# Powers of the state matrix on VectorE, two U tiles in one pass over the slabs, token rows in two buffers

## The chip, the cores and the metric

The kernel runs on all 8 cores of one Trainium2 chip. Each core has TensorE (matmuls, PE in the profile), VectorE (DVE), ScalarE (ACT), GpSimd (POOL) and SyncE (SP), which here only issues transfers. The cores work side by side on the same weights and different tokens and don't talk to each other. The metric is the device time in microseconds of the slowest core, taken as a median of runs; lower is better.

## What is computed

One inference step of a trunk layer with D = 1024, for 512 prompt tokens and 64 sample tokens. Cut to what matters here:

```
h = rmsnorm(x) ;  z = h @ w_in                       # -> u | q | k | v | gate_s | gate_a
abar = exp(dt*a) ;  bbar = (abar - 1)/a * b          # complex, 64 groups x 64 states
s[t] = abar * s[t-1] + bbar @ u[t]                   # the S5 scan
y_ssm = Re(c @ s) ; GLU ; att = banded attention(q, k, v)
x = x + rmsnorm((sigmoid(g_s)*(y_ssm @ p_ssm) + sigmoid(g_a)*(att @ p_att)) @ w_out)
x = x + cross_attention ;  x = x + squared-ReLU MLP
```

A core owns 64 prompt tokens and 8 sample tokens (72, "own"). What it needs of the scan's past it computes itself from the tokens ahead of its own, with a table of the powers abar^0 to abar^127.

## The kernel before, in words

**Weights** come as 164 slabs of 128x1024 f32 (512 KB) through a ring of 12 buffers (`raw`), in the order U (8), V (2), K (2), Q (8), GS (8), GA (8) and so on. A slab is used as two 16-bit halves: the high one is a view of the f32 words, the low one is made in place by one subtraction. Some slabs' low halves are made by VectorE (L799, `lows` in its program), the others by GpSimd (L406): U, V, K and the even Q slabs belong to VectorE, the odd Q slabs, GS and GA to GpSimd. SyncE waits for `slab_done` of the slab that had the buffer before it issues the next, so the Q slabs are loaded as U's last tile frees its buffers, GS0 to GS3 when V and K are done, GS4 and later behind the Q tiles.

**Tokens** come in five tiles: own (OWN_T, 72), E0_T, MIX_T (the sample's 64 and 64 prompt tokens), E1_T, E2_T. They are staged as features in two buffers (`x_stage`), ScalarE multiplies by the gain and makes the high half (`gain`, L506, L487), VectorE the low half (`norm_low`, L824, which raises `h_low`). The root of the mean square of a token comes from the same tokens as rows: ScalarE's own queue loads them into the one buffer `rows` (`load_rows`, L490), `row_norm` squares and sums them (L495, L498) and issues the next load behind its square, and VectorE inverts the root (`row_root_inverse`, L815). There are six such row loads.

**U tiles** (`u_tile`, L1262): for a token tile TensorE runs over the 8 U slabs, six matmuls of 512 columns for each. The order is OWN, E0, MIX, E1, E2. Between the slabs of E0 stand the turns of bbar (L1281) and the first of U's own (L1293), between those of MIX the second and sixteen small products `bu` (L1305), three per slab from the third on. ScalarE copies all of them out (`bu_out` into `own_s`). E2 waits for `h_low` 5, V for `u_cp` 4, K and Q for the tiles ahead.

**Powers**: GpSimd doubles the table (`powers`, L435 to L438 and the squares L441 to L445) for widths 1, 2, 4 to 64 from `trig_ready` 2 on, copies the small table `a_sub` between (L420, L421), and makes its low halves after that. The powers are first read by TensorE's turns after the attention scores; `a_sub` is read by VectorE's carried steps.

**VectorE's order** by hand: discretisation, low halves of U with `norm_low` and row roots between, bbar (L883 to L888), `norm_low` of MIX and E1, low halves of V and K, then (waiting for all sixteen `bu`) the local steps of the scan `local(1)` to `local(7)` (three dependent operations each, L902, L904, L906) with `norm_low(E2_T)`, the last row roots, own_n (L930) and oL (L936) between them, K's evacuation (L942), Q0's low half, seven dependent carried steps (L912 to L920), the low halves of Q2, Q4 and Q6, and the scores.

Of the kernel before, what the change touches and what calls it, by code (L numbers as in the profile page):

```python
# [22 lines left out]
ACT = mybir.ActivationFunctionType  # L23
# [110 lines left out]
def build(nc, a):  # L134
    ctx = ExitStack()
    with ctx:
# [36 lines left out]
        x_stage = [x0, x1_]  # L173
        B0 = o
# [76 lines left out]
        def sem(name):  # L251
# [11 lines left out]
        rows_loaded, row_root_ready, rr_ready, rr_ps, rr_b_ready, on_ready = map(sem, (  # L263
            "rows_loaded", "row_root_ready", "rr_ready", "rr_ps", "rr_b_ready", "on_ready"))
        (const_ready, o_ready, sq_ready, ss_ps, root_ready, h_full, h_high, h_low, u_ps, u_cp, dt_ready, angle_ready, trig_ready, tabs_clear, c_part_ready,
         bbar_ready, c_ready, b_ready, bt_ps, bt_cp, ut_ps, ut_cp, bu_ps, bu_cp, p_ready, turn_ps, turn_cp, m_ps, m_read, m_sum, own_done, smp_done, fixed, sub_powers,
# [3 lines left out]
             "p_ready", "turn_ps", "turn_cp", "m_ps", "m_read", "m_sum", "own_done", "smp_done", "fixed", "sub_powers", "ch_ready", "hp_ready", "inject_ready", "y_ps"))  # L270
# [49 lines left out]
        def _(sp):  # L320
# [5 lines left out]
            def tokens(n):  # L326
                if n >= 2:
                    sp.wait_ge(h_low, n - 1)
                src = a["x_own"] if n == OWN_T else a["x_tiles"][n - 1]
                sp.dma_start(x_stage[n % 2][:, :, 0:COLS[n]], src).then_inc(x_loaded[n], 16)  # L330
# [3 lines left out]
            tokens(0)  # L334
            slab(0)
            slab(1)
            tokens(1)
            for t in range(2, 8):
                slab(t)
                if t == 3:  # L340
                    sp.dma_start(c_raw[:], a["ssm_c"]).then_inc(bc_loaded, 16)
                    sp.dma_start(b_raw[:], a["ssm_b"]).then_inc(bc_loaded, 16)
# [8 lines left out]
            tokens(3)  # L351
            tokens(4)
# [47 lines left out]
        def _(pool):  # L400
# [9 lines left out]
            g.memset(powers[:, 0, :, 0:1], 1.0)  # L410
            seq(g.memset(powers[:, 1, :, 0:1], 0.0))
# [3 lines left out]


            def sub_tables():
                pool.wait_ge(bu_cp, 2 * KT)
                for part, c in ((0, 0), (1, 1)):
                    g.tensor_copy(a_sub[:, :, part], powers[:, c, :, 1:SUB + 1].rearrange("p r t -> p t r"))  # L420
                g.tensor_scalar(a_sub[:, :, 2], powers[:, 1, :, 1:SUB + 1].rearrange("p r t -> p t r"), -1.0, None,  # L421
                                ALU.mult).then_inc(sub_powers, 1)

            pool.wait_ge(trig_ready, 2)
            w = 1
            while w < P:
                if w == P // 2:
                    sub_tables()
                some = min(PAIRS, 512 // w)
                for r0 in range(0, PAIRS, some):  # L430
                    r = slice(r0, r0 + some)
                    sh = [P, 2, some, w]
                    cr, ci = (a_pow[:, c, r].unsqueeze(1).unsqueeze(3).broadcast_to(sh) for c in range(2))
# [13 lines left out]
                if w < P:  # L447
                    seq(last)
                else:
                    last.then_inc(p_ready, 1)  # L450
# [1265 lines left out]
```

## Time and profile before

| | us |
|---|---|
| median of 3 runs (512.3 to 513.73) | 512.59 |
| the profiled execution | 515.34 |
| its span on the slowest core (7) | 513.2 |
| spans of the other cores | 496.7 to 509.4 |
| busy on that core: TensorE | 376.5 (73%) |
| VectorE | 371.8 (72%) |
| GpSimd | 299.0 (58%) |
| ScalarE | 149.6 (29%) |

The rest of the execution's time, 2.1 us, lies around the span. Busy times are sums over the span, over stages with different limits; times in the rows below are microseconds from the start of the span on core 7. An operation's line can be that of a helper, as L799 and L406 for all low halves. A bracket behind a row gives the idle time of its engine before it and what ended that.

### The profile page before, as it was taken

The numbers are of one execution on the slowest core, as the hardware profiler recorded it, in microseconds if no ns is written. First come the engines' busy times: TensorE is split into PE (matmuls) and PEld (weight loads), VectorE is DVE, ScalarE is ACT, GpSimd is POOL, SyncE is SP. The second block draws the span as 40 slices with busy tenths as digits, with TensorE's granted clock in tenths as the row PEclk, the third lists the DMA queues.
The fourth block names the chain that finished last, engine by engine and source line by source line (L and its number), as shares of the span: only waits on it lengthen the run. The fifth ranks groups of instructions, "written<-read, shape, count | busy, mean of one in ns | idle before, by whom it ended". The sixth has DMA issues, their size and how long they took to land.

```text
span 513.2 us, 12605 instructions; the slowest of 8 cores (496.7 to 513.2 us)
## 1 busy us (share of the span) xinstructions
PE 376.5 (73%) x5458; PEld 297.8 (58%) x5458; DVE 371.8 (72%) x537; ACT 149.6 (29%) x411; POOL 299.0 (58%) x172
## 2 busy tenths in 40 slices
PE   0798899691255975699998747599997619656995
PEld 0344554271254653466997746499447619656995
DVE  4591527399955599888828698969761798999972
ACT  5748564310012623141204221123202314331000
POOL 5799959999637105908241565443295353435980
PEclk9989799987559679695899788899998858896898
DMA  8993005932237245120559999994997998998000
GB/s 223 334 308 91 0 1 147 292 133 82 83 90 239 85 125 163 42 83 0 152 222 274 321 338 335 336 344 139 324 342 274 318 352 269 327 338 330 3 5 24
DMA packets 29402, 101.18 MB, mean 197 GB/s; under 512 B 4572, under 2 KB 5468, under 8 KB 28836
## 3 DMA queue, kind: packets, MB, share of 16 engines
q1 hardware_dynamic: 28544, 97.47, 57.9%
q10 hardware_dynamic: 804, 2.92, 1.9%
q8 instruction: 43, 0.70, 0.6%
q14 instruction: 11, 0.09, 0.1%
HBM read 97.12 MB, written 3.25 MB: 196 GB/s over the span
## 4 chain that ended last, share of the span: by engine, by line
PE 52%; DVE 28%; issue 7%; DMA 6%; ACT 5%; SPq 1%; DVEq 0%; ACTq 0%
PE ps L1217 26%; PE ps L1262 5%; DVE raw L799 5%; PE ps L1539 4%; DMA raw<-in_slabs 3%; DMA rows<-in_x_rows 3%; PE ps L1466 2%; DVE pp L902 2%; PE ps L1403 2%; DVE mem_x L809 2%; PE ps L1305 2%; PE ps L1552 2%; DVE own_s L904 2%; DVE pp L915 1%; DVE pp L912 1%
## 5 line engine op out<-in xcount | busy, mean ns | idle before, releaser
L406 POOL TENSOR_TENSOR raw<-raw 128x1024 f16<-128x1024 f32 x72 | 188.9, 2638 | 141.2 <-DMA raw<-in_slabs 141.2
L799 DVE TENSOR_TENSOR raw<-raw 128x1024 f16<-128x1024 f32 x92 | 128.7, 1457 | 5.5 <-DMA raw<-in_slabs 5.4
L1262 PE MATMUL ps<-raw,hH 128*128 128x512 f16 (+3 forms) x160 | 55.3, 414 | 16.1 <-DVE raw L799 16.1
L1217 PE MATMUL ps<-oH,raw 128*128 128x72 f16 x384 | 28.6, 223 | 26.0 <-DVE raw L799 26.0
L1217 PE MATMUL ps<-xH,raw 128*128 128x72 f16 x640 | 36.6, 208 | 11.5 <-issue 5.8
L1217 PEld LDWEIGHTS ps<-oH,raw 128*128 128x128 bf16 (+1 forms) x384 | 26.4, 117 | 28.0 <-issue 27.3
L1217 PEld LDWEIGHTS ps<-xH,raw 128*128 128x128 bf16 (+1 forms) x640 | 35.9, 106 | 11.2 <-DVE xL L1157 6.1
L1217 PE MATMUL ps<-fH,raw 128*128 128x72 bf16 x512 | 37.9, 206 | 4.6 <-DVE fL L1185 3.1
L1217 PEld LDWEIGHTS ps<-fH,raw 128*128 128x128 bf16 (+1 forms) x512 | 37.4, 105 | 4.9 <-DVE fL L1185 3.2
L1217 PE MATMUL ps<-xL,raw 128*128 128x72 f16 x320 | 36.3, 208 | 5.1 <-issue 5.1
L1262 PEld LDWEIGHTS ps<-raw,hH 128*128 128x128 f16 (+1 forms) x160 | 16.9, 106 | 38.4 <-issue 16.6
L1217 PE MATMUL ps<-fL,raw 128*128 128x72 f16 x512 | 37.9, 206 | 0.0
L1217 PEld LDWEIGHTS ps<-fL,raw 128*128 128x128 bf16 (+1 forms) x512 | 37.5, 105 | 0.0
L1217 PEld LDWEIGHTS ps<-xL,raw 128*128 128x128 bf16 x320 | 33.4, 106 | 6.3 <-issue 6.3
L1262 PE MATMUL ps<-raw,hL 128*128 128x512 bf16 (+1 forms) x80 | 33.1, 414 | 0.0
L1403 PE MATMUL ps<-u_tok,turned 128*64 128x80 f32 x256 | 19.5, 282 | 15.4 <-DVE mb L995 14.0
L1217 PE MATMUL ps<-oL,raw 128*128 128x72 f16 x192 | 27.2, 223 | 0.0
L902 DVE TENSOR_TENSOR pp<-a_step,own_s 128x1152 f32<-128x1152 f32 x7 | 16.3, 2323 | 15.0 <-ACT own_s L487 14.9
L1403 PEld LDWEIGHTS ps<-u_tok,turned 128*64 128x64 f32 x256 | 13.6, 164 | 22.7 <-issue 20.1
L1217 PE MATMUL ps<-mmH,raw 128*128 128x256 f16 x128 | 23.0, 284 | 5.0 <-DVE raw L799 5.0
L436 POOL TENSOR_TENSOR p_tmp<-powers,a_pow 128x1024 f32<-128x1024 f32 (+4 forms) x11 | 24.4, 2216 | 0.0
L435 POOL TENSOR_TENSOR powers<-powers,a_pow 128x1024 f32<-128x1024 f32 (+4 forms) x11 | 19.6, 1778 | 7.9 <-DVE disc L864 7.2
(299 smaller groups left out, 1007.9 us busy)
## 6 DMA issues: line engine op xcount, KB each, us to landing
raw<-in_slabs SPq DMA_DIRECT2D x164, 512.0 KB, 10.6
rows<-in_x_rows ACTq DMA_DIRECT2D x5, 512.0 KB
x_stage<-in_x_tiles SPq DMA_DIRECT2D x4, 512.0 KB, 11.1
mem_x<-in_mem_tiles SPq DMA_DIRECT2D x2, 512.0 KB, 6.7
smk<-in_mem_k SPq DMA_DIRECT2D x1, 1024.0 KB, 13.1
smv<-in_mem_v SPq DMA_DIRECT2D x1, 1024.0 KB, 16.1
out_mem_k_new<-mkT SPq DMA_DIRECT2D x1, 1024.0 KB, 4.5
out_mem_v_new<-mv SPq DMA_DIRECT2D x1, 1024.0 KB, 5.5
```

Source lines behind the costliest of these rows:

```text
L406: g.tensor_tensor(low(t), raw[SLOT[t]][:], high(t), ALU.subtract).then_inc(low_pool, 1)
L435: g.tensor_tensor(powers[:, :, r, w:2 * w], powers[:, :, r, 0:w], cr, ALU.mult)
L436: seq(g.tensor_tensor(t_, powers[:, :, r, 0:w], ci, ALU.mult))
L799: v.tensor_tensor(low(t), raw[SLOT[t]][:], high(t), ALU.subtract).then_inc(low_dve, 1)
L809: last = v.scalar_tensor_tensor(x[:, k, 0:c], x[:, k, 0:c], vecs[:, gain, k:k + 1], rroot[:, 0:c], ALU.mult, ALU.mult)
L902: seq(v.tensor_tensor(pp[:], a_step[:].rearrange("p i c r -> p i (c r)").unsqueeze(2).broadcast_to(wide), by_block[:, :, j - 1].unsqueeze( ...
L904: seq(v.tensor_tensor(by_block[:, :, j], by_block[:, :, j], pp[:, 0], ALU.add))
L1217: last = mm(out, w[:, c], x[:, k0 + k], start=(start and k == 0 and p == 0), stop=(stop and k == KT - 1 and p == len(parts) - 1))
L1262: last = mm(out[:, half], x[:, k], w[:, c], start=(k == 0 and p == 0), stop=(k == KT - 1 and p == 2))
L1305: last = mm(ps[:, 6 + x % 2, c * 2 * OWN:(c + 1) * 2 * OWN], b_turn[:, m, c], uT_pad[:, m, j:j + 2, :].rearrange("p j t -> p (j t)"), star ...
L1403: last = mm(ps[64 * gi:64 * gi + 64, 6 + r // 2 % 2, o_:o_ + SLOTS * 16], turned[r % 3][:, c, 64 * gi:64 * gi + 64], u_tok[:, :, ch], star ...
L1539: last = mm(ps[:, 2 * m + half, :], x[:, k, m * P:(m + 1) * P], w[:, c], start=(k == 0 and p == 0), stop=(k == KT - 1 and p == 2))
```

## The change

1. The doubling of the powers moves from GpSimd to VectorE, as does `a_sub`. Widths 1, 2, 4 stand behind bbar, 8 behind `norm_low(MIX_T)`, 16 behind the mixed tile's row root, 32 behind `norm_low(E1_T)`, 64 behind own_n. V's and K's low halves, and all seven local steps, come after width 64.
2. U's own tile and E0 run over the slabs together; the turns of bbar and U and the sixteen `bu` (four per slab) all stand between the slabs of MIX.
3. Token rows come over SyncE's queue into two buffers, `rows` and the third slot of `u_tok`; `x_own` is loaded once, into its own place, and the own tile's gain reads it from there. bbar's and c's inputs come ahead of slabs 6 and 7. ScalarE's order changes with it: gain(E1) stands behind the fourth `bu_out`, the mixed row norm between the two turned halves of U, the copy oH ahead of u_out(E1).

```diff
@@ SyncE
-            tokens(0)
+            sp.dma_start(x_own[:], a["x_own"]).then_inc(x_loaded[OWN_T], 16)
             slab(0)
-            slab(1)
-            tokens(1)
-            for t in range(2, 8):
+            tokens(E0_T)
+            for t in range(1, 6):
                 slab(t)
...
+            by_rows(OWN_T)
+            sp.dma_start(c_raw[:], a["ssm_c"]).then_inc(bc_loaded, 16)
+            sp.dma_start(b_raw[:], a["ssm_b"]).then_inc(bc_loaded, 16)
+            slab(6)
+            slab(7)
+            by_rows(E0_T)
             sp.dma_start(ident[:], a["identity"]).then_inc(ident_loaded, 16)
             sp.dma_start(pick[:], a["pick"]).then_inc(pick_loaded, 16)
-            tokens(2)
-            sp.dma_start(x_own[:], a["x_own"]).then_inc(xres_loaded, 16)
+            tokens(MIX_T)
+            by_rows(MIX_T)
+            tokens(E1_T)
+            by_rows(E1_T)
             sp.dma_start(sinks[:], a["sinks"]).then_inc(sinks_loaded, 16)
             sp.dma_start(cv[:], a["win_v"]).then_inc(cache_loaded, 16)
             for t in range(8, RING):
                 slab(t)
-            tokens(3)
-            tokens(4)
+            tokens(E2_T)
+            by_rows(E2_T)
+            by_rows(KV_ROWS)
             sp.wait_ge(h_low, 5)
@@ SyncE, new
+            def by_rows(i):
+                if i >= 2:
+                    sp.wait_ge(row_root_ready, i - 1)
+                sp.dma_start(row_stage[i % 2][0:ROWS[i]], a["x_rows"][i, 0:ROWS[i]]).then_inc(rows_loaded[i % 2], 16)
@@ ScalarE
             act.wait_ge(tabs_clear, 2)
-            own_turned(0)
-            gain(E1_T)
-            u_out(E0_T)
-            own_turned(1)
+            for half in range(2):
...
+                if half == 0:
+                    row_norm(MIX_T)
...
             for x in range(2 * KT):
                 bu_out(x)
-            gain(E2_T)
+                if x == 3:
+                    gain(E1_T)
             u_out(MIX_T)
             key_diagonals()
+            gain(E2_T)
             row_norm(E1_T)
@@ VectorE
+            def double(w):
+
+                some = min(PAIRS, 512 // w)
+                for r0 in range(0, PAIRS, some):
...
+                    v.tensor_tensor(powers[:, :, r, w:2 * w], powers[:, :, r, 0:w], cr, ALU.mult)
+                    seq(v.tensor_tensor(t_, powers[:, :, r, 0:w], ci, ALU.mult))
+                    v.tensor_tensor(powers[:, 0, r, w:2 * w], powers[:, 0, r, w:2 * w], t_[:, 1], ALU.subtract)
+                    seq(v.tensor_tensor(powers[:, 1, r, w:2 * w], powers[:, 1, r, w:2 * w], t_[:, 0], ALU.add))
+                v.tensor_tensor(d(16), a_pow[:, 0], a_pow[:, 0], ALU.mult)
+                v.tensor_tensor(d(17), a_pow[:, 1], a_pow[:, 1], ALU.mult)
+                tt(d(18), a_pow[:, 0], a_pow[:, 1], ALU.mult)
+                v.tensor_tensor(a_pow[:, 0], d(16), d(17), ALU.subtract)
+                last = v.tensor_tensor(a_pow[:, 1], d(18), d(18), ALU.add)
...
             v.tensor_tensor(bbar[:, 1], t0, t1, ALU.add).then_inc(bbar_ready, 1)
+            row_root_inverse(E0_T)
+            for w in (1, 2, 4):
+                double(w)
             norm_low(MIX_T)
+            double(8)
             row_root_inverse(MIX_T)
+            double(16)
             norm_low(E1_T)
-
-
+            double(32)
+            norm_low(E2_T)
+            for i in (E1_T, E2_T, KV_ROWS):
+                row_root_inverse(i)
+            dve.wait_ge(rr_b_ready, 2)
+            dve.wait_ge(on_ready, 1)
+            v.tensor_tensor(own_n[:], own_n[:], rr_b[:, COL0[OWN_T]:COL0[OWN_T] + OWN].unsqueeze(1).broadcast_to([P, KT, OWN]),
+                            ALU.mult).then_inc(on_ready, 1)
+            double(64)
+            dve.wait_ge(o_ready, 1)
+            dve.wait_ge(on_ready, 2)
+            v.tensor_tensor(oL[:], own_n[:], oH[:], ALU.subtract).then_inc(o_ready, 1)
             lows(SLAB["Q", 0])
...
+            for j in range(1, SUB - 1):
+                seq(local(j))
             last = local(SUB - 1)
             last.then_inc(smp_done, 1)
...
+            for part, c in ((0, 0), (1, 1)):
+                v.tensor_copy(a_sub[:, :, part], powers[:, c, :, 1:SUB + 1].rearrange("p r t -> p t r"))
+            seq(v.tensor_scalar(a_sub[:, :, 2], powers[:, 1, :, 1:SUB + 1].rearrange("p r t -> p t r"), -1.0, None, ALU.mult))
@@ TensorE
-            u_tile(OWN_T)
+            for n, ks in ((OWN_T, [0, 1, 2]), (E0_T, [0]), (OWN_T, [3]), (E0_T, [1]), (OWN_T, [4]), (E0_T, [2]), (OWN_T, [5]), (E0_T, [3, 4]),
+                          (OWN_T, [6]), (E0_T, [5]), (OWN_T, [7]), (E0_T, [6, 7])):
+                u_tile(n, ks=ks)
...
             def with_mixed(k):
-                if k == 0:
-                    turn_own(1)
-                for x in range(3 * k - 6, min(3 * k - 3, 2 * KT)) if k >= 2 else ():
-                    bu(x)
+                if k < 2:
+                    turn_bbar(2 * k)
+                    turn_bbar(2 * k + 1)
+                elif k < 4:
+                    turn_own(k - 2)
+                else:
+                    for x in range(4 * k - 16, 4 * k - 12):
+                        bu(x)
```

## Rows read from the trace of the kernel before

**Rows 1.** The page: shares of the span in the chain that ended last

```profile
PE 52%; DVE 28%; issue 7%; DMA 6%; ACT 5%; SPq 1%; DVEq 0%; ACTq 0%
```

**Rows 2.** That chain in order of time: start us, us, what

```profile
42.86 1.35 PE ps L1262 x6
...
53.14 3.47 PE ps L1305 x12
...
81.28 5.82 DMA rows<-in_x_rows
...
88.30 8.21 DMA rows<-in_x_rows
...
144.92 1.30 DVE raw L799
```

**Rows 3.** Busy by stretch: length, PE, PEld, DVE, ACT, POOL, PEclk, DMA, GB/s

```profile
10.00:20.00 10.00, 7.21 (x21) 3.26 (x22) 7.79 (x21) 8.44 (x18) 4.33 (x8) 1.00 1.00 328
```

**Rows 4.** TensorE in time: start us, us, engine, line, operation, out<-in, count

```profile
12.79 0.61 PE L1262 MATMUL ps<-raw,hH 128*72 128x512 bf16 x1 [12.79 <-DVE raw L799]
...
45.91 0.39 PE L1262 MATMUL ps<-raw,hH 128*128 128x512 bf16 x1
...
95.97 0.39 PE L1262 MATMUL ps<-raw,hH 128*128 128x512 f16 x1
```

**Rows 5.** VectorE in order of time, 0 to 60 us

```profile
14.31 0.19 DVE L855 TENSOR_TENSOR a_pow<-disc 128x32 f32<-128x32 f32 x1
14.41 0.18 DVE L856 SCALAR_TENSOR_TENSOR a_pow<-disc 128x32 f32<-128x32 f32 x1
...
27.18 2.61 DVE L799 TENSOR_TENSOR raw<-raw 128x1024 f16<-128x1024 f32 x2
...
35.09 0.69 DVE L888 TENSOR_TENSOR bbar<-u_tok 128x512 f32<-128x512 f32 x1
...
52.26 6.73 DVE L799 TENSOR_TENSOR raw<-raw 128x1024 f16<-128x1024 f32 x4
```

**Rows 6.** ScalarE in order of time, same columns

```profile
50.95 1.62 ACT L487 ACTIVATE uT_pad<-ps 32x288 f32<-32x288 f32 x4
...
73.22 0.67 ACT L487 ACTIVATE own_s<-ps 128x288 f32<-128x288 f32 x1 [1.17 <-PE ps L1305]
73.69 2.40 ACT L506 ACTIVATE x_stage<-x_stage,vecs 128x128 f32<-128x128 f32 x8
...
81.67 0.29 ACT L498 ACTIVATE row_root<-row_sum,eps 128x1 f32<-128x1 f32 x1 [0.41 <-ACT rows L495]
...
98.32 2.06 ACT L607 ACTIVATE own_n<-x_own,vecs 128x72 f32<-128x72 f32 x8
```

**Rows 7.** VectorE in order of time, 95 to 150 us

```profile
98.12 2.08 DVE L902 TENSOR_TENSOR pp<-a_step,own_s 128x1152 f32<-128x1152 f32 x1
...
111.64 1.36 DVE L902 TENSOR_TENSOR pp<-a_step,own_s 128x1152 f32<-128x1152 f32 x1
113.03 0.76 DVE L904 TENSOR_TENSOR own_s<-own_s,pp 128x576 f32<-128x576 f32 x1
...
126.08 2.33 DVE L904 TENSOR_TENSOR own_s<-own_s,pp 128x576 f32<-128x576 f32 x1
...
139.29 0.22 DVE L918 TENSOR_TENSOR own_s<-own_s,pp 128x64 f32<-128x64 f32 x1
139.55 1.81 DVE L920 TENSOR_TENSOR own_s<-own_s,pp 128x64 f32<-128x64 f32 x1
...
144.92 3.81 DVE L799 TENSOR_TENSOR raw<-raw 128x1024 f16<-128x1024 f32 x3
```

**Rows 8.** GpSimd in order of time, same columns

```profile
41.58 1.93 POOL L435 TENSOR_TENSOR powers<-powers,a_pow 128x1024 f32<-128x1024 f32 x1
...
114.64 20.75 POOL L406 TENSOR_TENSOR raw<-raw 128x1024 f16<-128x1024 f32 x8
139.39 1.90 POOL L406 TENSOR_TENSOR raw<-raw 128x1024 f16<-128x1024 f32 x1 [4.00 <-DMA raw<-in_slabs]
```

More of the change, by code:

```diff
@@ L173, in build @@
         x_stage = [x0, x1_]
+        row_stage = [rows, u_tok[:, 2]]
         B0 = o
@@ L414, in _ @@
             g.memset(uT_pad[:], 0.0).then_inc(tabs_clear, 1)
[L417 to L433, printed above, removed]
-                    t_ = p_tmp[:, :, 0:some * w].rearrange("p c (r n) -> p c r n", n=w)
-                    g.tensor_tensor(powers[:, :, r, w:2 * w], powers[:, :, r, 0:w], cr, ALU.mult)
-                    seq(g.tensor_tensor(t_, powers[:, :, r, 0:w], ci, ALU.mult))
-                    g.tensor_tensor(powers[:, 0, r, w:2 * w], powers[:, 0, r, w:2 * w], t_[:, 1], ALU.subtract)
-                    seq(g.tensor_tensor(powers[:, 1, r, w:2 * w], powers[:, 1, r, w:2 * w], t_[:, 0], ALU.add))
-                d = lambda n: disc[:, n]
-                g.tensor_tensor(d(16), a_pow[:, 0], a_pow[:, 0], ALU.mult)
-                g.tensor_tensor(d(17), a_pow[:, 1], a_pow[:, 1], ALU.mult)
-                seq(g.tensor_tensor(d(18), a_pow[:, 0], a_pow[:, 1], ALU.mult))
-                g.tensor_tensor(a_pow[:, 0], d(16), d(17), ALU.subtract)
-                last = g.tensor_tensor(a_pow[:, 1], d(18), d(18), ALU.add)
-                w *= 2
[L447 to L450, printed above, removed]
             while todo[0] < SLAB["GA", 5]:
@@ L850, in _ @@
             lows(SLAB["U", 2])
+            v.memset(powers[:, 0, :, 0:1], 1.0)
+            v.memset(powers[:, 1, :, 0:1], 0.0)
             dve.wait_ge(trig_ready, 1)
@@ L865, in _ @@
             dve.wait_ge(trig_ready, 2)
-            lows(SLAB["U", 4])
-            row_root_inverse(OWN_T)
-            lows(SLAB["U", 6])
+            lows(SLAB["U", 3])
             norm_low(E0_T)
             lows(SLAB["U", KT - 1] + 1)
-            row_root_inverse(E0_T)
+            row_root_inverse(OWN_T)
+            def double(w):
+                some = min(PAIRS, 512 // w)
+                for r0 in range(0, PAIRS, some):
+                    r = slice(r0, r0 + some)
+                    sh = [P, 2, some, w]
+                    cr, ci = (a_pow[:, c, r].unsqueeze(1).unsqueeze(3).broadcast_to(sh) for c in range(2))
+                    t_ = p_tmp[:, :, 0:some * w].rearrange("p c (r n) -> p c r n", n=w)
+                    v.tensor_tensor(powers[:, :, r, w:2 * w], powers[:, :, r, 0:w], cr, ALU.mult)
[7 more added lines that the diff above has]
+                last = v.tensor_tensor(a_pow[:, 1], d(18), d(18), ALU.add)
+                if 2 * w < P:
+                    seq(last)
+                else:
+                    last.then_inc(p_ready, 1)
             v.tensor_tensor(d(13), d(12), ar, ALU.mult)
@@ L1246, in key_scales, with u_tile @@
                 last.then_inc(rr_ps, 1)
-            def u_tile(n, between=None):
-                pe.wait_ge(h_low, n + 1)
-                if n >= 2:
-                    pe.wait_ge(u_cp, n - 1)
+            def u_tile(n, between=None, ks=range(KT)):
+                if ks[0] == 0:
+                    pe.wait_ge(h_low, n + 1)
+                    if n >= 2:
+                        pe.wait_ge(u_cp, n - 1)
                 xh, xl = h_of(hH, n), h_of(hL, n)
                 out = u_bank(n, slice(0, COLS[n]))
-                for k in range(KT):
+                for k in ks:
                     if n == OWN_T:
```

73 lines of the change are left out of this document (19 added, 54 removed).

## The prediction

> **What bounds the kernel now.** I read the chain of work that ended last first. TensorE holds half of it and VectorE over a quarter [rows 1], so one engine's busy share says little, and the stretch that the change touches, from 0 to about 165 us, has to be read by itself. In the chain in order of time [rows 2] the U tiles run at 1.35 us for one slab and one token tile (six matmuls). They are followed by the small f32 products of b_turn and uT_pad from 53.14 us. Then two loads of token rows stand in the chain, 5.82 and 8.21 us, and behind them VectorE's own chain up to its low half of Q2 at 144.92. TensorE's rows [rows 4] show when it starts (12.79), when the mixed tile starts (45.91) and when U ends (95.97, plus 0.4). VectorE's rows of the later stretch [rows 7] are where the reader should look longest: the product at 98.12 opens the last five of the seven local steps of the scan, and from there to 144.92 VectorE is never idle. TensorE waits for it with V, K and the first Q slabs. So what matters is when VectorE enters that chain, how much work is in it, and how often something holds it up.
>
> **What holds it up.** The same product on the same shape takes 1.36 us at 111.64 and its follower 0.76 us at 113.03, but 2.33 us at 126.08; a 64-element add takes 0.22 us at 139.29 and 1.81 us a step later [rows 7]. The difference is 1.57 to 1.59 us both times. GpSimd runs a low half in exactly these moments: eight of them in 20.75 us (2.6 us each), and single ones of 1.90 us from 139.39 [rows 8]. I take 1.6 us of VectorE stall for each GpSimd operation of that size that falls into a chain of dependent VectorE operations. Independent ones in a row suffer less: four low halves took 6.73 us where three alone take 3.81 [rows 5, 7], so 1.7 us over for all four. The Trainium skill, "SBUF — State Buffer", section "SBUF: two separate sides", calls the pair of ports that these engines share an exclusive lock, held for the whole instruction. If each of the ten low halves counted below cost the whole 1.9 us, the sum would come out 3 us longer than mine; the rows show a little less, since VectorE's operation is issued when GpSimd's has already begun.
>
> **Part 1: U's own and first tile together, new order of loads.** E0's token rows, 0.52 MB that came over the other queue ahead of slab 7, now come behind it: at 328 GB/s [rows 3] that is 1.6 us, so the last low half of U ends near 28.2 instead of 29.8 [rows 5]. TensorE has 16 steps of 1.35 us from 12.8, two of them at half the clock (another 2.4 us), and ends near 37 instead of 45.9 [rows 2, 4]. The mixed tile then waits for its low half: VectorE needs 6.0 us from the last U slab to bbar (29.8 to 35.8 [rows 5]), then doubles 1, 2 and 4, then 1.25 us for the tile. Cost of doubling on VectorE, nowhere in the trace, from the nearest rows: 0.76 us for 576 elements is 1.2 to 1.25 us for 1024 and 0.69 for 512 [rows 5, 7]; a 32-element operation costs 0.10 us behind an independent one, and its own 0.19 with a gap of 0.03 behind one it needs [rows 5]. Widths 1, 2, 4, 8 are then 1.4, 1.6, 1.9, 2.8 us, width 16 is 4.4, width 32 8.2, width 64 15.7 (four rounds of 1.14+1.26+0.61+0.73, and 0.7 for the squares): 36 us in all. From below, GpSimd's own 1.93 us for 1024 [rows 8] halved would give 12 us for width 64; from above, GpSimd's time itself gives 26. I keep 15.7, since it is VectorE's own rate. The Trainium skill, "GPSIMD Engine Reference", section 4.1, puts two-input operations on VectorE because GpSimd is some 2 times slower; by that figure width 64 would cost about 13 us and the kernel would end 3 us earlier than I say. The mixed tile so starts near 40, 6 us sooner. But it now carries the turns of bbar and of U (some 2.8 us), and the sixteen bu products wait until five slabs are done, until ScalarE has turned both halves of U (copies of 1.6 us [rows 6] and a short one for each) with a row norm of some 1.5 us between them. First bu: 53.5, against 53.14. The gain of 6 us is gone again.
>
> **Part 2: bu to own_n.** Four bu products between slabs instead of three: 2.6 us a group, 3 slabs between; ScalarE's gain(E1), 2.4 us [rows 6] and 1.1 for its copy, behind the fourth copy stalls TensorE for some 2.3. Last copy near 71.9 instead of 73.9 [rows 6]. From there ScalarE needs 8.1 us to the root of E1's rows (73.9 to 82.0 [rows 6]), so 80. Now the load order pays: E2's rows have long arrived, the last rows are issued at 80 and land near 84 (the earlier loads took 5.8 and 8.2 us [rows 2] beside bias and slabs; they now go ahead of these). own_n is ready near 87.9 instead of 98.32+2.06 [rows 6]; before, VectorE filled the difference with a local step. Beginning of the chain that counts: 87.9 against 98.1, **minus 10.2 us**. On VectorE widths 8, 16 and 32 fit into its idle time ahead (it waits for row roots and gains anyway), so 20 of the 36 us cost nothing. If that cover were gone they would come on top.
>
> **Part 3: what VectorE has to do from there.** Added to the chain: width 64, 15.7; the four low halves of V and K, 5.1 (1.27 each [rows 7]), which stood in idle time before [rows 5]; local steps 1 and 2, 2 x 2.98 (1.36+0.76+0.76 and the gaps [rows 7]) = 6.0, which were done by 86; the three small copies of a_sub, 1.2, formerly GpSimd's. Sum **plus 28.0 us**. V and K on TensorE follow from about 113, but K's result is needed only after the local steps, so that wait costs nothing further; the ring slots of V and K come free later and so do GS0 to GS3.
>
> **Part 4: stalls.** Before, by the same prices, the work from 98.1 to the end of Q2's low half is 26.1 us (5 x 2.98, own_n and oL 0.76 each, K 0.35 twice, Q0 1.3, carried 28 x 0.23 = 6.4, Q2 1.27) and it took 48.1: 22.0 us of stalls. Ten low halves of GpSimd account for 16, its doublings for 6. After, GpSimd has nothing but its low halves: Q1, Q3, Q5, Q7 arrive from 90 on and fall into width 64, GS0 to GS3 come when V and K are done and fall into the local steps, GS4 and GS5 follow Q0 and Q1 as they do now, into the carried steps. Again ten, again 16. **Minus 6.0 us.**
>
> Sum: -10.2 + 28.0 - 6.0 = **+11.8 us**: Q2's low half ends near 158.0 instead of 146.2. Everything behind it hangs on it in the same way as now (Q, the scores, the turned powers, the sums), and the ring is full at that time in both, so nothing is fetched ahead; I let the shift stand in full. The profiled execution took 515.34 us (span 513.2, 2.1 around it), 2.75 above the median of the runs, 512.59. So 527.1 for a profile like it and 524.4 for the median.
>
> **Rivals.** (a) *GpSimd's low halves no longer hold VectorE up.* If all ten fall beside waits or independent operations, the 16 us go and the shift is -4.2: 508.4. It ends on the faster side. It decides as soon as fewer than three of the ten meet a chain. Against it: doubling has two waits for itself in each round of 3.7 us, and the low halves are due every 3 us at that time. For it: the four V and K halves lost only 1.7 us together. (b) *The entry comes sooner or the added work is smaller*: ScalarE's chain ends 3 us sooner, width 64 costs 13, two or three low halves find a gap: shift 2 to 8, about 518. (c) *The idle time isn't used*: width 16 waits behind the mixed tile's row root (ScalarE makes it between the two copies of U), and width 32 stands ahead of E2's low half. If either holds a U tile, TensorE, gain(E2) and own_n go with it, 5 to 8 us more: about 531. The change would then not do what its words say. (d) *No difference*: shift under 1.5 us, from (b) and half of (a) together, or because later stages wait for transfers anyway. Against it: the ring's transfers wait for slabs to be used, which shift too.
>
> **Chances.** Forecast (shift 8 to 16) 0.56, (b) 0.17, (c) 0.12, (a) 0.10, (d) 0.05. A difference of 0.3% (1.5 us) is about what a measurement of this kernel can tell from none. Faster 0.10, same 0.05, slower 0.85. The range goes from 514, which leaves out (a) and (d), to 532, which takes in most of (c): about 0.18 left out.
>
> **What would show it.** In the profile after: first bu product at 53 to 54; own_n's product on VectorE at 86 to 90; then width 64 for 20 to 24 us with GpSimd's low halves inside; V on TensorE only from about 113, after 15 to 20 us of idle time; a local step taking 3 us alone and more beside GpSimd; Q2's low half ending at 154 to 162; the scores 12 us later. Wrong would be: own_n far from 88 (parts 1 and 2), width 64 far from 16 us net (its price), operations of 1.2 us that stay 1.2 beside a low half (the stalls), or a shift at 158 that isn't there at the end (the last step).

## The result, and the profile after

| | before | after |
|---|---|---|
| median of 4 runs each, us | 513.13 (512.3 to 513.73) | 521.65 (518.91 to 522.92) |
| profiled execution, us | 515.34 | 522.92 |
| its span on the slowest core, us | 513.2 (core 7) | 521.1 (core 1) |
| mean of the eight spans, us | 504.3 | 513.1 |
| VectorE starts own_n's product, mean of the cores | 102.0 | 84.6 |
| VectorE starts the low halves of Q2, Q4, Q6, mean | 144.5 | 152.5 |
| VectorE starts the scores, mean | 159.3 | 166.7 |

The kernel is slower: 1.016 times the time before, 95% interval 1.012 to 1.020, or 8.5 us where 11.8 were forecast. Some executions have a lower granted clock on one die and take up to 4% longer; times and ratios below leave them out, and only the starts of e9 come from one (cores 4 and 5 at 0.83). The three lower rows of the table say where the loss is. own_n's product runs 17 us sooner than before. Before, it stood behind the third local step, which opened the chain at 96.1 (mean of the cores), so the entry to the chain moved by 11.5 us, from 96.1 to 84.6. Q2's low half comes 8.0 us later. What follows takes the same time as before: from Q2's low half to the end 359.8 us became 360.6 (means of the cores).

Page of the changed kernel: the busy lines, and the shares of the chain that ended last. They answer to [rows 1].

```profile
PE 371.8 (71%) x5458; PEld 294.6 (57%) x5458; DVE 397.9 (76%) x621; ACT 148.9 (29%) x411; POOL 209.8 (40%) x88
...
PE 42%; DVE 39%; issue 7%; ACT 6%; DMA 4%; SPq 1%; DVEq 0%; ACTq 0%
```

GpSimd lost 89 us of work, VectorE gained 26, and it is VectorE's share of the chain that rose, from 28% to 39%. VectorE gained less than the 36 us of the doubling: its busy time counts an operation that is held up in full, and before, GpSimd's doublings had held its operations up too.

TensorE and ScalarE on core 1 up to own_n, in order of time (start us, us, engine, line, operation, out<-in, count, idle time before and what ended it; as [rows 4] and [rows 6]):

```profile
38.49 0.40 PE L1254 MATMUL ps<-raw,hH 128*128 128x512 bf16 x1 [1.73 <-DVE hL L789]
...
50.36 1.22 PE L1299 MATMUL ps<-uT_pad,b_turn 128*128 128x144 f32 x8 [2.65 <-ACT uT L460]
...
108.59 0.37 PE L1334 MATMUL ps<-raw,hH 128*128 128x256 bf16 x1 [18.27 <-DVE raw L764]
```

```profile
54.71 2.40 ACT L474 ACTIVATE x_stage<-x_stage,vecs 128x128 f32<-128x128 f32 x8
...
67.34 1.17 ACT L460 ACTIVATE own_s<-ps 128x288 f32<-128x288 f32 x2 [0.35 <-PE ps L1299]
...
79.86 1.06 ACT L465 ACTIVATE u_tok<-u_tok 128x1024 f32<-128x1024 f32 x1 [2.28 <-DMA u_tok<-in_x_rows]
81.64 2.06 ACT L572 ACTIVATE own_n<-x_own,vecs 128x72 f32<-128x72 f32 x8
```

The mixed tile starts at 38.5, after TensorE has waited 1.7 us for its low half. The first bu product runs at 50.4, the last copy of bu ends at 68.5, and the last row load lands at 79.8, where ScalarE has waited 2.3 us for it. TensorE then has nothing for 18.3 us before V.

VectorE on core 1, same columns: its idle stretches up to own_n, then the chain to Q2's low half, as [rows 5, 7]:

```profile
25.36 1.36 DVE L764 TENSOR_TENSOR raw<-raw 128x1024 f16<-128x1024 f32 x1 [0.34 <-DMA raw<-in_slabs]
...
48.36 0.17 DVE L780 RECIPROCAL rr<-row_root 128x1 f32<-128x1 f32 x1 [7.17 <-ACT row_root L466]
...
58.30 1.23 DVE L789 TENSOR_TENSOR hL<-x_stage,hH 128x1024 f16<-128x1024 f32 x1 [5.23 <-ACT hH L460]
...
74.94 1.23 DVE L789 TENSOR_TENSOR hL<-x_stage,hH 128x1024 f16<-128x1024 f32 x1 [7.33 <-ACT hH L460]
...
83.81 0.76 DVE L891 TENSOR_TENSOR own_n<-own_n,rr_b 128x576 f32<-128x576 f32 x1 [2.28 <-ACT own_n L572]
84.48 1.22 DVE L846 TENSOR_TENSOR powers<-powers,a_pow 128x1024 f32<-128x1024 f32 x1
...
88.20 2.84 DVE L846 TENSOR_TENSOR powers<-powers,a_pow 128x1024 f32<-128x1024 f32 x1
90.96 1.21 DVE L847 TENSOR_TENSOR p_tmp<-powers,a_pow 128x1024 f32<-128x1024 f32 x1
92.21 2.26 DVE L848 TENSOR_TENSOR powers<-powers,p_tmp 128x512 f32<-128x512 f32 x1
94.40 0.68 DVE L849 TENSOR_TENSOR powers<-powers,p_tmp 128x512 f32<-128x512 f32 x1
95.11 2.82 DVE L846 TENSOR_TENSOR powers<-powers,a_pow 128x1024 f32<-128x1024 f32 x1
97.86 2.91 DVE L847 TENSOR_TENSOR p_tmp<-powers,a_pow 128x1024 f32<-128x1024 f32 x1
...
107.16 4.96 DVE L764 TENSOR_TENSOR raw<-raw 128x1024 f16<-128x1024 f32 x4
...
119.34 2.33 DVE L907 TENSOR_TENSOR own_s<-own_s,pp 128x576 f32<-128x576 f32 x1
...
146.17 1.80 DVE L923 TENSOR_TENSOR own_s<-own_s,pp 128x64 f32<-128x64 f32 x1
...
151.54 3.78 DVE L764 TENSOR_TENSOR raw<-raw 128x1024 f16<-128x1024 f32 x3
```

Widths 8, 16 and 32 (15.5 us) are done before 68, and VectorE still idles 7.2, 5.2, 7.3 and 2.3 us around them: they cost nothing. Widths 1, 2 and 4 (31.8 to 37.2) are not quite free. They stand ahead of the mixed tile's low half, for which TensorE waits; e4 below, where GpSimd makes them, starts that tile 1.4 us sooner (37.2 against 38.6, means). From 83.8 on there is no idle time until Q2's low half, as there was none from 98.1 before. Width 64 (84.5 to 106.5) takes 22.0 us, four of its operations 1.6 to 1.7 us longer than their like; of the local steps four operations are held up, of the carried steps two. GpSimd in the same time:

```profile
88.07 1.90 POOL L417 TENSOR_TENSOR raw<-raw 128x1024 f16<-128x1024 f32 x1 [80.05 <-DMA raw<-in_slabs]
90.97 2.96 POOL L417 TENSOR_TENSOR raw<-raw 128x1024 f16<-128x1024 f32 x1 [1.00 <-DMA raw<-in_slabs]
...
122.78 5.21 POOL L417 TENSOR_TENSOR raw<-raw 128x1024 f16<-128x1024 f32 x2 [1.71 <-DMA raw<-in_slabs]
...
149.01 1.90 POOL L417 TENSOR_TENSOR raw<-raw 128x1024 f16<-128x1024 f32 x1 [1.12 <-DMA raw<-in_slabs]
```

Four low halves stand in width 64, four in the local steps (the one at 118.36, the two here, one at 128.69), two in the carried steps: ten, and ten held-up operations.

### The profile page after: what moved, and what is told of

The parts are those of the page before. It is cut to its first block, busy times and chain, and to the rows that moved or that the text cites. A ratio compares the mean times of both kernels' runs of the same rounds, so it can differ in the third digit from the quotient of the medians.

```text
span 521.1 us, 12605 instructions; the slowest of 8 cores (506.4 to 521.1 us)
## 1 busy us (share of the span) xinstructions
PE 371.8 (71%) x5458; PEld 294.6 (57%) x5458; DVE 397.9 (76%) x621; ACT 148.9 (29%) x411; POOL 209.8 (40%) x88
## 4 chain that ended last, share of the span: by engine, by line
PE 42%; DVE 39%; issue 7%; ACT 6%; DMA 4%; SPq 1%; DVEq 0%; ACTq 0%
PE ps L1208 21%; DVE raw L764 8%; PE ps L1529 4%; DMA raw<-in_slabs 3%; DVE mem_x L774 2%; PE ps L1456 2%; PE ps L1393 2%; DVE own_s L907 2%; DVE fL L1176 2%; DVE pp L905 2%; PE ps L1542 2%; DVE powers L846 2%; DVE pp L918 1%; PE ps L1299 1%; DVE own_s L921 1%
## 5 line engine op out<-in xcount | busy, mean ns | idle before, releaser
L417 POOL TENSOR_TENSOR raw<-raw 128x1024 f16<-128x1024 f32 x72 | 191.4, 2669 | 254.4 <-DMA raw<-in_slabs 254.2
L1254 PE MATMUL ps<-raw,hH 128*128 128x512 bf16 (+3 forms) x160 | 53.2, 403 | 14.1 <-DVE raw L764 12.4
L1208 PE MATMUL ps<-fH,raw 128*128 128x72 bf16 x512 | 35.6, 202 | 4.3 <-DVE raw L764 4.3
L1208 PEld LDWEIGHTS ps<-fH,raw 128*128 128x128 bf16 (+1 forms) x512 | 35.3, 103 | 4.5 <-issue 4.5
L1254 PEld LDWEIGHTS ps<-raw,hH 128*128 128x128 f16 (+1 forms) x160 | 16.5, 103 | 35.0 <-issue 15.1
L1208 PE MATMUL ps<-fL,raw 128*128 128x72 f16 x512 | 35.6, 202 | 0.0
L1208 PEld LDWEIGHTS ps<-fL,raw 128*128 128x128 bf16 (+1 forms) x512 | 35.3, 103 | 0.0
L1208 PE MATMUL ps<-mmH,raw 128*128 128x256 f16 x128 | 25.4, 302 | 6.3 <-DVE raw L764 6.3
L1393 PE MATMUL ps<-u_tok,turned 128*64 128x80 f32 x256 | 19.0, 276 | 15.1 <-DVE mb L986 12.2
L1334 PE MATMUL ps<-raw,hH 128*64 128x256 bf16 (+3 forms) x48 | 9.9, 321 | 18.3 <-DVE raw L764 18.3
L1208 PEld LDWEIGHTS ps<-oL,raw 128*128 128x128 bf16 x192 | 22.2, 117 | 0.0
L1183 DVE TENSOR_TENSOR f<-relu 128x72 f32<-128x72 f32 x32 | 18.0, 562 | 5.1 <-ACT relu L582 2.0
```

Source lines behind the costliest of these rows:

```text
L417: g.tensor_tensor(low(t), raw[SLOT[t]][:], high(t), ALU.subtract).then_inc(low_pool, 1)
L1183: v.tensor_tensor(f[j % 2][:], relu[j % RELUS][:], relu[j % RELUS][:], ALU.mult).then_inc(f_ready, 1)
L1208: last = mm(out, w[:, c], x[:, k0 + k], start=(start and k == 0 and p == 0), stop=(stop and k == KT - 1 and p == len(parts) - 1))
L1254: last = mm(out[:, half], x[:, k], w[:, c], start=(k == 0 and p == 0), stop=(k == KT - 1 and p == 2))
L1393: last = mm(ps[64 * gi:64 * gi + 64, 6 + r // 2 % 2, o_:o_ + SLOTS * 16], turned[r % 3][:, c, 64 * gi:64 * gi + 64], u_tok[:, :, ch], star ...
```

## The experiments

Parts 1 to 3 are those of the change. Theory: the doubling moved to VectorE is what costs (width 64, V's and K's low halves and two local steps behind own_n), the other two parts gain, and ten low halves of GpSimd cost 1.6 us each wherever they meet VectorE's chain. Rivals: the loads and the U order cost; GpSimd's low halves cost little; the end isn't tied to this stretch. Starts below are means over the eight cores.

| | ratio to before (95%) | own_n | Q2's low half | scores |
|---|---|---|---|---|
| before | 1 | 102.0 | 144.5 | 159.3 |
| after | 1.016 (1.012 to 1.020) | 84.6 | 152.5 | 166.7 |
| e4 powers on GpSimd | 0.989 (0.979 to 0.998) | 89.5 | 137.9 | 152.6 |
| e5 powers only | 1.037 (1.026 to 1.047) | 96.8 | 163.5 | 177.9 |
| e2 low halves of zeros | 0.983 (0.977 to 0.989) | 84.9 | 136.6 | 151.1 |
| e3 no width 64 | 0.985 (0.980 to 0.990) | 84.4 | 137.4 | 151.7 |
| e1 V and K early | 1.005 (1.001 to 1.009) | 85.4 | 148.6 | 163.0 |
| e6 width 64 last | 1.016 (1.011 to 1.021) | 85.3 | 138.3 | 168.9 |
| e7 by need | 0.990 (0.985 to 0.994) | 85.9 | | 157.2 |
| e8 by need, split | 0.988 (0.983 to 0.993) | 84.9 | | 148.1 |
| e11 no gaps | 1.014 (1.010 to 1.018) | 85.1 | 151.8 | 166.1 |
| e9 VectorE's own low halves | 0.987 (0.982 to 0.993) | 84.9 | | 152.7 |
| e10 e7 and e9 | 0.980 (0.972 to 0.987) | 85.8 | | 151.4 |
| e12 e10, scores first | 0.973 (0.968 to 0.978) | 85.6 | | 130.8 |

**Undo part 1** (e4): the changed kernel with GpSimd's doubling and VectorE's old order.

```diff
+            pool.wait_ge(trig_ready, 2)
+            w = 1
+            while w < P:
+                if w == P // 2:
+                    sub_tables()
...
-            for w in (1, 2, 4):
-                double(w)
...
-            double(64)
+            seq(local(1))
+            seq(local(2))
+            norm_low(E2_T)
```

> The changed kernel with its first part alone undone: the powers and a_sub are GpSimd's again and VectorE has its old order from bbar on (V's and K's low halves behind norm_low(E1), the local steps interleaved with the last row roots, own_n and oL). The two U tiles in one pass and the token rows over SyncE's queue stay. Theory (the loss is the work added to VectorE's chain behind own_n, the other parts bring the entry forward): entry at about 84 as in the changed kernel; GpSimd's doublings then stall more of the local steps than before, so Q2's low half near 138 to 140, 6 to 8 us before the first kernel, about 507 us. Rival (the new order of loads or the paired U tiles costs the time): 515 us or more.

Measured 505.05 us. Parts 2 and 3 gain 1.1% by themselves. own_n is ready on ScalarE at 82.6, 1.9 us sooner than in the changed kernel (means); its product runs 5 us later, since in the old order it stands behind the third local step. So the loss is part 1's. VectorE and GpSimd of this kernel, core 1:

```profile
59.47 6.20 DVE L802 TENSOR_TENSOR raw<-raw 128x1024 f16<-128x1024 f32 x4
...
84.91 2.34 DVE L905 TENSOR_TENSOR own_s<-own_s,pp 128x576 f32<-128x576 f32 x1
87.28 1.73 DVE L907 TENSOR_TENSOR own_s<-own_s,pp 128x576 f32<-128x576 f32 x1
```

```profile
58.54 2.13 POOL L448 TENSOR_TENSOR powers<-powers,p_tmp 128x512 f32<-128x512 f32 x1
60.63 6.13 POOL L449 TENSOR_TENSOR powers<-powers,p_tmp 128x512 f32<-128x512 f32 x1
```

The stalls also go the other way: the doubling's add at L449, 1.28 us elsewhere, takes 6.13 beside VectorE's four low halves, which lose 1.2 us in all.

**Part 1 alone** (e5): the kernel before with VectorE's doubling, a_sub and order, its own loads and U order.

```diff
-            pool.wait_ge(trig_ready, 2)
-            w = 1
-            while w < P:
...
+            for w in (1, 2, 4):
+                double(w)
...
+            double(64)
```

> The first kernel with only the first part of the change: the powers and a_sub on VectorE, in the changed kernel's order from bbar on; loads, U tiles, ScalarE and TensorE as before. Theory: own_n's product stays where the row loads over ScalarE's queue put it, near 101, and from there VectorE's chain is as long as in the changed kernel, 69 us, so Q2's low half near 170 and about 535 us. Rival (the doublings fit the idle time, the loss is elsewhere): within 3 us of 513.

Measured 531.67 us. Part 1 alone costs 3.7%, and own_n's product is 5 us sooner than before, 12 us later than after. Its bill (19 us at Q2's low half) and that of e4 (-6.6) add up to 12.4, while both together give 8.0. The 4.4 us between lie behind own_n: from its product to Q2's low half e4 needs 48.4 us, the kernel before 42.5. A chain that begins sooner meets more of what GpSimd still has to double, as in e4's rows above; in the changed kernel that work is gone from GpSimd. The cores of the kernel before show the same: cores 1 and 4, which enter the chain first (92.8 and 93.0), need 50.5 us from there to Q2's low half, and core 3, the last (99.5), needs 46.0.

**GpSimd's ten low halves made quiet** (e2).

```diff
+                if t < SLAB["GS", 6]:
+                    g.memset(low(t), 0.0).then_inc(low_pool, 1)
+                    return
                 g.tensor_tensor(low(t), raw[SLOT[t]][:], high(t), ALU.subtract).then_inc(low_pool, 1)
```

> The changed kernel in which GpSimd writes zeros as the low halves of Q1, Q3, Q5, Q7 and GS0 to GS5 instead of subtracting: it reads nothing from SBUF for them. What is left out is the low part of these ten weight slabs. Theory (each of the ten costs VectorE's chain 1.6 us): no operation of the chain is stretched any more, 16 us gained, Q2's low half near 136.5 and about 505.6 us. Rival (the stretched operations are not GpSimd's doing, or TensorE waits for something else meanwhile): under 5 us gained.

Measured 504.28 us. Q2's low half comes 15.9 us sooner: ten times 1.6. Width 64 on VectorE, and GpSimd beside it, core 0:

```profile
88.50 0.68 DVE L852 TENSOR_TENSOR powers<-powers,p_tmp 128x512 f32<-128x512 f32 x1
89.22 1.22 DVE L849 TENSOR_TENSOR powers<-powers,a_pow 128x1024 f32<-128x1024 f32 x1
...
100.92 0.18 DVE L857 TENSOR_TENSOR a_pow<-disc 128x32 f32<-128x32 f32 x1
```

```profile
88.65 1.25 POOL L418 MEMSET raw<- 128x1024 f16 x1 [80.64 <-DMA raw<-in_slabs]
91.91 1.23 POOL L418 MEMSET raw<- 128x1024 f16 x1 [2.01 <-DMA raw<-in_slabs]
```

It runs from 85.5 to 101.0, 15.5 us, with no operation held up, though GpSimd writes at the same moments. So it isn't GpSimd's activity as such but its subtraction, which also reads, that holds VectorE up.

**Width 64 left out** (e3).

```diff
+            for c in range(2):
+                g.memset(powers[:, c, :, P // 2:], 0.0)
...
-            double(64)
+            v.tensor_tensor(d(16), a_pow[:, 0], a_pow[:, 0], ALU.mult).then_inc(p_ready, 1)
```

> The changed kernel without the doubling to width 64 (left out: the upper half of the table of powers is zero, so the terms of tokens 64 and more positions back are missing). Theory (width 64 is 15.5 us of work in the chain; the stalls stay, since the low halves of GpSimd then meet the local steps, but one or two may fall beside the independent low halves of V and K): 15.5 to 18 us gained, 504 to 506 us. Rival (it is covered by GpSimd's or TensorE's waits): under 5 us.

Measured 503.6 us, Q2's low half 15.1 us sooner, not the 22.0 that width 64 takes from start to end: its own work goes, the four low halves in it meet the next operations instead (ten operations held up on every core, as in the changed kernel).

**V's and K's low halves early** (e1).

```diff
             double(32)
+            lows(SLAB["Q", 0])
             norm_low(E2_T)
...
-            lows(SLAB["Q", 0])
```

> The changed kernel with one move: the four low halves of V and K stand behind width 32, in VectorE's idle time ahead of norm_low(E2), instead of behind width 64. Theory: they leave the chain, 4.9 us, and V starts on TensorE at about 91 instead of 108.6; Q2's low half near 148, about 516.8 us. Rival (V's and K's late start matters by itself, since the ring slots for GS0 to GS3 come free with them): more than 8 us gained. Rival (they were covered): no difference, 521.6.

Measured 515.65 us, 3.9 us sooner at Q2's low half: the four low halves (5.0 us) go into idle time. own_n's product is 0.8 us later, no more than it varies (84.4 to 85.3) among the kernels here that are the same up to it. V is done sooner, so four more of GpSimd's low halves now meet width 64, and eight of its operations are held up, none of the local steps: another place, the same ten.

**Width 64 behind Q's low halves** (e6).

```diff
-            double(64)
...
             lows(SLAB["GS", 0])
+            double(64)
```

> The changed kernel with one move: width 64 behind the low halves of Q2, Q4 and Q6, where VectorE waits 11 us for the scores. Theory: the local steps begin near 90 instead of 112; the ten stalls stay, most of them now in the local steps; Q2's low half near 136; width 64 then delays the scores by some 6 to 8 us beyond the wait it fills: scores near 157 instead of 166, about 512 us. Rival (its 15.5 us and its stalls go in full): 500 us.

Measured 519.71 us: a miss. Q2's low half did come 14.2 us sooner, but width 64 then took 27 us, and the scores stood behind it. VectorE and GpSimd, core 6:

```profile
142.72 1.22 DVE L846 TENSOR_TENSOR powers<-powers,a_pow 128x1024 f32<-128x1024 f32 x1
...
168.40 0.68 DVE L849 TENSOR_TENSOR powers<-powers,p_tmp 128x512 f32<-128x512 f32 x1
169.76 1.75 DVE L945 SCALAR_TENSOR_TENSOR scores<-ps,bias 128x1536 f32<-128x1536 f32 x1
```

```profile
146.72 18.10 POOL L417 TENSOR_TENSOR raw<-raw 128x1024 f16<-128x1024 f32 x7 [8.45 <-DMA raw<-in_slabs]
```

Q's slabs on TensorE free the ring, so low halves arrive one behind the other just there. What was left out of the expectation is that stalls follow TensorE's progress, not the clock.

**VectorE's order by need** (e7): V and K early, local steps as soon as bu is out, with own_n between them, then the carried steps and Q's low halves, the rest of width 32 and width 64 last. **The same with width 64 split around the scores** (e8).

```diff
-            double(32)
...
-            double(64)
...
             lows(SLAB["Q", 0])
+            double(32, 0, 1)
...
+            seq(local(1))
+            seq(local(2))
+            norm_low(E2_T)
...
             lows(SLAB["GS", 0])
+            double(32, 1)
+            double(64)
```

In e8 the last line is `double(64, 0, 2)`, and `double(64, 2)` stands behind negm.

> The changed kernel with VectorE's work in the order of need: V's and K's low halves and one round of width 32 behind norm_low(E1), the local steps as soon as the last bu is out (68) with the row roots, own_n and oL between them, then a_sub, the carried steps and the low halves of Q0, Q2, Q4, Q6 with K's evacuation between, and only then the rest of width 32 and width 64. Theory (VectorE's order was the bound, and TensorE's V and K, 91 to 107, is next): Q2's low half near 106, the powers ready and the scores read near 131, the end near 487 us. Rival (later stages take the gain back, waiting for transfers): 495 to 505 us.

> As the run by need, with the last two of the four rounds of width 64 behind the scores' operations instead of ahead of them. Theory: the scores are read near 121, the powers are ready near 136, and TensorE's turns, which wait for both, begin at about the same time as in the other: within 2 us of it.

Measured 506.42 and 505.9 us: e7 a gain, but a miss by 19 us. GpSimd on core 2:

```profile
98.94 11.81 POOL L417 TENSOR_TENSOR raw<-raw 128x1024 f16<-128x1024 f32 x5 [1.50 <-DMA raw<-in_slabs]
...
132.72 15.89 POOL L417 TENSOR_TENSOR raw<-raw 128x1024 f16<-128x1024 f32 x6 [0.59 <-DMA raw<-in_slabs]
```

With V, K and Q done sooner, seventeen low halves meet VectorE's chain before the scores instead of ten. In e8 the scores start 9 us sooner than in e7 and the kernel ends as e7 does: the turns of the powers behind the scores need the table, and wait for it.

**No gaps in width 64** (e11): a second temporary, so that two products of the next eight groups stand between a product and the sum that needs it; the last squares cut to one. The question is whether GpSimd gets in only where VectorE waits for its own last result.

```diff
+            p_tmp2 = u_own[:].rearrange("p (c n) -> p c n", c=2)
...
+                for i in (0, 2):
+                    n = [products(i), products(i + 1)]
+                    sums(i, n[0])
+                    sums(i + 1, n[1])
...
-            double(64)
```

> The changed kernel with width 64 in another order: two rounds side by side with a second temporary, so that no operation waits for the one right ahead of it and VectorE has no gap (the squares behind it, 0.6 us, are cut to one). The question is when GpSimd gets in. Theory (a low half of GpSimd gets in only where VectorE has a gap between dependent operations): at most one or two operations of width 64 are stretched instead of four, GpSimd's four low halves are themselves held back, and they then meet the local steps; the time stays within 3 us of the changed kernel, 519 to 521. Rival (it gets in between any two operations): four stretched operations in width 64 as before, each GpSimd low half about 1.9 to 2.9 us.

Measured 519.95 us. VectorE, core 6:

```profile
87.31 1.22 DVE L908 TENSOR_TENSOR p_tmp<-powers,a_pow 128x1024 f32<-128x1024 f32 x1
88.44 2.92 DVE L905 TENSOR_TENSOR powers<-powers,a_pow 128x1024 f32<-128x1024 f32 x1
...
95.32 2.38 DVE L915 TENSOR_TENSOR powers<-powers,u_own 128x512 f32<-128x512 f32 x1
97.61 2.38 DVE L916 TENSOR_TENSOR powers<-powers,u_own 128x512 f32<-128x512 f32 x1
```

Still four held up by 1.7 us each, on every core, among them a product that needs nothing of the one ahead (88.44) and a sum behind a sum (97.61). So gaps are not the condition, and the prediction's "independent ones in a row suffer less" is not a property of independence.

**VectorE makes the ten low halves itself** (e9), and **that with the order by need** (e10).

```diff
-ON_POOL = [name in ("GS", "GA") or name == "PATT" and j not in (4, 6) or
-           name not in ("U", "V", "K", "PATT") and (t % 3 == 1 if t >= SLAB["XQ", 0] else t % 2 == 1) for t, (name, j) in enumerate(SLAB_LIST)]
+ON_POOL = [name in ("GS", "GA") and t >= SLAB["GS", 6] or name == "PATT" and j not in (4, 6) or
+           name not in ("U", "V", "K", "Q", "GS", "GA", "PATT") and (t % 3 == 1 if t >= SLAB["XQ", 0] else t % 2 == 1) for t, (name, j) in enumerate(SLAB_LIST)]
...
-            lows(SLAB["GS", 0])
+            lows(SLAB["GS", 6])
```

> The changed kernel with ten low halves (Q1, Q3, Q5, Q7, GS0 to GS5) made by VectorE, in its own order (Q1 behind K's evacuation, the rest behind the carried steps), instead of by GpSimd. Theory (each on GpSimd stalls VectorE's chain 1.6 us, on VectorE it costs 1.27, and GS0 to GS5 fall into VectorE's 11 us wait for the scores): no stretched operations, Q2's low half near 138, the last Q low half near 145, the scores read near 153 instead of 166, about 509 us. Rival (GpSimd's work is done beside VectorE's, so giving it back costs VectorE 12.7 us and gains at most the half of the stalls): 518 us or more.

> The order by need of the earlier run and those ten low halves on VectorE, GS0 to GS5 behind width 64 and ahead of the scores. Theory: no stall in the local and carried steps, Q0's low half near 103, width 64 between 118 and 134 and a few stalls of GpSimd's remaining seven low halves more, scores read near 143 to 147 instead of 158, the end near 491 to 495 us. Rival (what the order by need gave away was not stalls): 503 us or more.

e9 measured 506.12 us. No operation of VectorE's chain is held up on any core. A low half costs VectorE 1.24 to 1.27 us of work and GpSimd's costs it 1.6 of stall, and the last of them stand where VectorE of the changed kernel idles 10.8 us ahead of the scores. VectorE and GpSimd, core 1:

```profile
139.51 14.91 DVE L764 TENSOR_TENSOR raw<-raw 128x1024 f16<-128x1024 f32 x12
154.31 1.76 DVE L945 SCALAR_TENSOR_TENSOR scores<-ps,bias 128x1536 f32<-128x1536 f32 x1
```

```profile
147.02 20.21 POOL L417 TENSOR_TENSOR raw<-raw 128x1024 f16<-128x1024 f32 x7 [139.01 <-DMA raw<-in_slabs]
```

e10 measured 503.09, against 491 to 495 expected. Q0's low half did come near 103 (103.5), and ahead of the scores 6 operations are held up instead of e7's 17, so what the order by need had given away was stalls. But six later low halves, which GpSimd still makes, met the rest of width 32 (from 117 on), and even the squares of 32 elements. With everything else ahead of the scores, those started at 151.4.

**Scores ahead of width 64** (e12): e10 with another order around the scores; the diff is against e10.

```diff
             double(32, 1)
-            double(64)
-            lows(SLAB["GS", 6])
+            lows(SLAB["GS", 2])
...
             v.tensor_scalar(negm[:], mx[:], -1.0, None, ALU.mult).then_inc(negm_ready, 1)
+            double(64)
+            lows(SLAB["GS", 6])
```

> The order by need with ten low halves on VectorE, and now the scores' operations ahead of width 64: rest of width 32, low halves of GS0 and GS1, scores, width 64, low halves of GS2 to GS5. Theory (VectorE's chain is the bound until the sums begin, and its wait of 4.5 us between the scores and the first sum is filled now): the first sum near 158 instead of 162.5, the end 4 us before the earlier run, near 499 us. Rival (ScalarE's exponentials or TensorE's first gates were on the path): no difference.

Measured 497.99 us (495.67 to 501.2), 0.973 of before: faster than both kernels. VectorE, core 1:

```profile
122.28 1.76 DVE L852 TENSOR_TENSOR disc<-a_pow 128x32 f32<-128x32 f32 x1
...
132.11 1.76 DVE L952 SCALAR_TENSOR_TENSOR scores<-ps,bias 128x1536 f32<-128x1536 f32 x1
...
138.23 1.21 DVE L846 TENSOR_TENSOR powers<-powers,a_pow 128x1024 f32<-128x1024 f32 x1
...
153.76 5.07 DVE L764 TENSOR_TENSOR raw<-raw 128x1024 f16<-128x1024 f32 x4
```

The scores start 20.6 us sooner than in e10, the mean span falls by 4.3 only: the first sum of the turned products moves from 162.5 to 158.7 on core 1, since TensorE's turns wait for the table, which is complete at 153.8; VectorE's four low halves of 153.76 lie in that wait. Two things gate that stage, and after the scores the table is the one that comes last.

## Why the prediction was right, and where it missed

**Sign and bound** held: slower, by VectorE's chain between own_n and Q2's low half. e4 and e5 show that part 1 of the change costs and that parts 2 and 3 gain. The forecast was 3.3 us too large: 8.5 us measured for 11.8, and 8.0 at Q2's low half, which is the lower edge of the forecast's own 8 to 16. The parts below are the prediction's.

**The step that missed most is the entry**, the -10.2 us. The prediction reckoned with core 7 and put own_n's product at 87.9. Core 7 of the changed kernel:

```profile
85.52 0.76 DVE L891 TENSOR_TENSOR own_n<-own_n,rr_b 128x576 f32<-128x576 f32 x1 [2.28 <-ACT own_n L572]
...
153.29 3.80 DVE L764 TENSOR_TENSOR raw<-raw 128x1024 f16<-128x1024 f32 x3
```

The entry is 12.6 us sooner there (98.1 to 85.5), 11.5 on the mean. The error grows along the way. On core 7 the last low half of U ended at 27.0, not 28.2; first bu 50.6, not 53.5; last copy of bu 68.9, not 71.9; last rows landed at 81.5, not 84. The first 1.2 us are the estimate of the loads: from 20 to 30 us the queues of core 7 moved 338 GB/s, against 319 before. A further 1.7 us arose between the mixed tile (38.8) and the first bu (11.8 us later, where 13.5 were forecast). ScalarE's two turned halves with the row norm between them are not the reason, as they took 5.4 us (45.1 to 50.5), about what the prediction priced. The surplus lies ahead of them, and the prediction doesn't say how its 13.5 divide; that stays open.

**What follows the entry** was put at +22.0 (28.0 of work, 6.0 of stalls fewer) and measured +21.0 on core 7 (46.8 to 67.8) and +19.5 on the mean (48.4 to 67.9). The mean is lower because most other cores entered sooner before the change, and then lost more to GpSimd's doublings: at the operations' unstalled times 23.9 us of stalls on the mean, 22.3 on core 7. In sum, on the mean, -11.5 + 27.3 - 7.8 = 8.0.

**Part 3** held. Width 64 net of stalls took 15.5 us in the changed kernel (22.0 less 6.5) and in e2, for 15.7 forecast; e3 gives 15.1 for its absence. Here the same operation of 1024 elements takes 1.93 us on GpSimd [rows 8] and 1.22 on VectorE, a factor of 1.6. The Trainium skill, "GPSIMD Engine Reference", section 4.1, has a factor of about 2, by which width 64 was estimated at 13; the measurement decides. V's and K's low halves cost 5.0 (4.96 at 107.16), and e1 shows that idle time takes them up, for 3.9. Widths 8 to 32 were hidden, and neither 16 nor 32 held a U tile, so rival (c) is out. The prediction's "20 of the 36 us cost nothing" counts widths 1, 2 and 4 too. These it had put ahead of the mixed tile itself; without them (e4) that tile starts 1.4 us sooner and own_n is ready 1.9 us sooner.

**Part 4** held for the changed kernel: ten low halves, 16 us. The ten held-up operations of the profile sum to 16.1 (6.5 in width 64, 6.3 in the local steps, 3.3 in the carried ones), and e2 gives back 15.9 when they are quiet. Rival (a) is out; its premise, that independent operations escape, is refuted by e11. The rows show 1.6 us of stall for a low half of GpSimd of 1.9, and in e2 none where GpSimd only writes zeros. The Trainium skill, "SBUF — State Buffer", section "SBUF: two separate sides", has the lock held for a whole instruction. That e4's add took 6.13 us instead of 1.28 while VectorE ran four low halves agrees with a lock that either engine can hold. What decides which one gives way was not settled by these runs: width 64 in e11 is a row of operations too, and gave way each time.

**The last step** held: the shift at Q2's low half, 8.0 us, is there at the end (spans 8.8 longer on the mean). The scores' part of it was put at 12 and is 7.4. What the prediction didn't see is that the powers are a second gate behind the scores, idle in this kernel and first in e8 and e12.

**The bounds.** 521.65 lies in the range, between the forecast's 524.4 and rival (b)'s 518. The first condition of (b), an entry 3 us sooner, nearly happened (2.4 us on core 7, 3.3 on the mean); a cheaper width 64 did not, nor did low halves that find a gap.

## What to carry to other kernels

Idle time of an engine is worth what fits ahead of its next wait: of the 36 us moved here, 15.5 (widths 8 to 32) were free, the 5.4 of widths 1 to 4 held a tile back by 1.4, and the 15.5 behind the last wait stood on the path in full. Count what another engine costs it per operation that meets it, not per microsecond, and expect that number to follow the buffers' release: width 64 moved later and a chain reordered by need each met seventeen low halves ahead of the scores instead of ten (e6, e7), and it paid to let VectorE make them itself (1.27 us instead of 1.6 of stall, and most of them in a wait that was there anyway). Then look for what gates the next stage and order by that: the order by need, those low halves on VectorE and the table behind the scores together turned +1.6% into -2.7%.

## What the runs showed that was not expected

A stall's size doesn't depend on the operation held up: 1.6 to 1.7 us on one of 1024 elements (1.22 to 2.92) and on one of 32 (0.18 to 1.76 or 1.88). It is smaller beside GpSimd's shorter operations: in e4 a sum of 0.76 us takes 1.73 beside the doubling's sums of 512 elements, which need 1.28. Copies of 256 elements were held up as well: the two of a_sub took 4.09 us together in e7. VectorE's low halves in a row hold GpSimd up instead: in e4 one of its adds took 6.13 us beside four of them, and in e9 twelve took 14.91 us, no more than they need, though GpSimd's own low halves stood beside them from 147.0. A memset of GpSimd of the same size, 1.25 us, holds nothing up.
